# Modulation in pairs of features, with the projections dt, x 0 and x 1 interleaved

**Trace summary.** How to read it: one execution, slowest core, us unless ns; L and a number is a source line. 1 busy time by engine, 2 the same in 40 slices (tenths; PEclk the granted TensorE clock), 3 DMA queues, 4 the chain that set the end, 5 groups by cost and what they waited for, 6 DMA issues and landing times.

```text
span 397.8 us, 7559 instructions; the slowest of 8 cores (389.4 to 397.8 us)
## 1 busy us (share of the span) xinstructions
PE 336.3 (85%) x2862; PEld 274.1 (69%) x2862; DVE 231.3 (58%) x335; ACT 176.7 (44%) x239; POOL 101.6 (26%) x91
## 2 busy tenths in 40 slices
PE   1866788989995999999999599749539999999993
PEld 0723466867773766679886476439429999999992
DVE  2036564878777243154224413874969877869872
ACT  1413145515467233135522225241346789785741
POOL 1000485004464305350234335340901000000000
PEclk9975789999998799999999857957758999999997
DMA  7999999887989996996437943530914999999900
GB/s 173 315 330 349 310 333 257 310 302 234 331 261 302 316 339 218 320 309 255 143 111 223 257 130 91 179 154 5 367 52 126 358 320 339 343 344 332 405 30 30
DMA packets 18582, 98.49 MB, mean 248 GB/s; under 512 B 3735, under 2 KB 3996, under 8 KB 9076
## 3 DMA queue, kind: packets, MB, share of 16 engines
q1 hardware_dynamic: 12708, 79.98, 60.0%
q0 software_dynamic: 5840, 18.04, 14.7%
HBM read 96.87 MB, written 1.14 MB: 246 GB/s over the span
## 4 chain that ended last, share of the span: by engine, by line
PE 60%; DVE 14%; DMA 11%; issue 7%; ACT 4%; POOL 2%; SPq 1%; DVEq 1%; ACTq 0%; POOLq 0%
PE bank L546 27%; PE bank L538 8%; PE bank L539 8%; DMA ring<-in_weights 5%; PE bank L482 4%; DMA pages<-in_pages_k,idx 3%; DMA pages<-in_pages_v,idx 3%; ACT arena L828 2%; POOL pages L448 2%; DVE ring_r L329 2%; PE bank L656 2%; PE bank L567 2%; DVE arena L1392 2%; PE bank L745 1%; DVE arena L1408 1%
## 5 line engine op out<-in xcount | busy, mean ns | idle before, releaser
L546 PE MATMUL bank<-high_r,arena_r 128*72 128x256 f32 (+1 forms) x352 | 67.3, 293 | 2.6 <-DVE arena_r L1138 2.6
L546 PE MATMUL bank<-ring_r,arena_r 128*72 128x256 f32 (+1 forms) x216 | 62.7, 290 | 0.0
L538 PE MATMUL bank<-arena_r,high_r 128*128 128x260 f32 x224 | 59.7, 288 | 1.8 <-DVE ring_r L329 1.8
L539 PE MATMUL bank<-arena_r,high_r 128*128 128x260 f32 x224 | 58.4, 282 | 0.8 <-issue 0.8
L329 DVE TENSOR_TENSOR ring_r<-ring,high_r 128x2048 fp32r<-128x2048 f32 x19 | 47.0, 2481 | 15.8 <-ACT high_r L319 15.8
L448 POOL DMA_INDIRECT pages<-in_pages_k,idx x32 | 36.9, 1154 | 65.4 <-PE bank L656 58.5
L546 PE MATMUL bank<-pages_r,arena_r 128*72 128x256 f32 x288 | 52.0, 282 | 0.0
L319 ACT ACTIVATE high_r<-ring 128x2048 fp32r<-128x2048 f32 x22 | 41.7, 1905 | 21.7 <-PE bank L546 15.4
L546 PEld LDWEIGHTS bank<-high_r,arena_r 128*72 128x72 f32 (+1 forms) x352 | 48.0, 150 | 4.3 <-issue 4.3
L828 ACT ACTIVATE arena<-bank 128x260 f32<-128x260 f32 (+8 forms) x54 | 23.9, 474 | 58.1 <-PE bank L539 27.0
L538 PEld LDWEIGHTS bank<-arena_r,high_r 128*128 128x128 f32 x224 | 42.2, 188 | 7.8 <-issue 7.7
(11 more groups left out here) (257 smaller groups left out, 572.1 us busy)
## 6 DMA issues: line engine op xcount, KB each, us to landing
ring<-in_weights SPq DMA_DIRECT2D x56, 1024.0 KB
arena<-in_weights SPq DMA_DIRECT2D x12, 1024.0 KB, 10.1
vtk<-in_weights SPq DMA_DIRECT2D x4, 1024.0 KB
arena<-in_x_feat SPq DMA_DIRECT2D x2, 1040.0 KB, 9.4
arena<-in_gains SPq DMA_DIRECT2D x2, 288.0 KB
pages<-in_pages_k,idx POOLq DMA_INDIRECT x32
pages<-in_pages_v,idx POOLq DMA_INDIRECT x32
near<-bias_table POOLq DMA_DIRECT2D x2, 192.0 KB, 7.1
```

The source lines that it names most:

```text
L538: mm(b0[0:m, 0:HF], w_[:, f, c0:c0 + m], x[:, f, 0:HF], start=st, stop=en)
L539: ins = mm(b1[0:m, 0:HF], w_[:, f, c0:c0 + m], x[:, f, HF:T], start=st, stop=en)
L546: ins = mm(out, x_[:, f, m0:m0 + m], w_[:, j, :], start=start and j == 0 and k == 0, stop=stop and j == len(fs) - 1 and k == 2)
```

**Timings so far.**

| what | before |
|---|---|
| device time, median of 3 | 398.54 us (397.33 to 401.16) |
| the profiled execution | 399.38 us |
| its span, slowest core (core 5) | 397.8 us |
| PE busy | 336.3 us (85%) |
| DVE busy | 231.3 us (58%) |
| ACT busy | 176.7 us (44%) |
| DMA | 98.49 MB, mean 248 GB/s |

**Task.**

```python
def _modulation(c, w, b):
    m = (jax.nn.silu(c) @ w + b)[:, None, :]
    return jnp.split(m, 6, axis=-1)
...
    sh1, sc1, ga1, sh2, sc2, ga2 = mods
    B, T, _ = x.shape
    h = _rmsnorm(x, g_mix) * (1 + sc1) + sh1
    proj = h @ w_in
    q, k, v, z, xbc, dt_raw = jnp.split(proj, SPLITS, axis=-1)
...
    xbc_act, conv_state = _causal_conv(xbc, conv_prefix, conv_w, conv_b)
```

**Modification.** The first slots now come as `ada 0`, `ada 4`, the weights of x 0 and x 1, then `ada 1`, `ada 5`, `ada 2`, `ada 6`, `ada 3`, `ada 7`: each pair of `ada` slots is shift and scale of two features. After each pair VectorE and ScalarE make h for these two features, and TensorE adds them into dt, x 0 and x 1 at once, in six banks (0 to 3 of the pairs, and 5 and 7 for x 1). `ada 8`, `ada 9`, q and x 2 follow. The list MIDDLE changes further on too: the score products K 2 to K 7 stand later in it, K 7 directly before `new`, the score product of the new tokens.

```diff
 MIDDLE = [
-    ("dt", 0), ("x", 0), ("ada", 8), ("ada", 9), ("x", 1), ("own", "q"), ("mod", 4), ("dt_sum", 0), ("ada", 10), ("turn_q", 0), ("dt_sum", 1),
-    ("x", 2), ("ada", 11), ("K", 0), ("dt_sum", 2), ("x", 3), ("mod", 5), ("turn_t", 0), ("ada", 12), ("K", 1), ("ada", 13), ("x", 4), ("mod", 6),
-    ("ada", 14), ("K", 2), ("x", 5), ("ada", 15), ("conv", 5), ("K", 3), ("own", "C"), ("mod", 7), ("ada", 16), ("K", 4), ("ada", 17),
-    ("own", "z"), ("turn_c", 0), ("mod", 8), ("ada", 18), ("k", 0), ("ada", 19), ("K", 5), ("k", 1), ("mod", 9), ("ada", 20),
-    ("ada", 21), ("K", 6), ("k", 2), ("mod", 10), ("ada", 22), ("ada", 23), ("K", 7), ("k", 3), ("mod", 11), ("new", 0),
+    ("x", 0), ("x", 1), ("dt", 0), ("ada", 8), ("ada", 9), ("own", "q"), ("mod", 4), ("dt_sum", 0), ("ada", 10), ("turn_q", 0), ("dt_sum", 1),
+    ("x", 2), ("ada", 11), ("K", 0), ("dt_sum", 2), ("x", 3), ("mod", 5), ("turn_t", 0), ("ada", 12), ("K", 1),
+    ("ada", 13), ("x", 4), ("mod", 6), ("ada", 14), ("x", 5), ("conv", 5), ("K", 2), ("own", "C"), ("ada", 15), ("own", "z"), ("turn_c", 0), ("mod", 7),
+    ("ada", 16), ("K", 3), ("ada", 17), ("k", 0), ("mod", 8), ("ada", 18), ("K", 4), ("ada", 19), ("k", 1), ("mod", 9), ("ada", 20), ("K", 5),
+    ("ada", 21), ("k", 2), ("mod", 10), ("ada", 22), ("K", 6), ("ada", 23), ("k", 3), ("mod", 11), ("K", 7), ("new", 0),
...
-EARLY = (0, 1, 4, 5, 2, 3, 6, 7)
+EARLY = [("ada", 0), ("ada", 4), ("x", 0), ("ada", 1), ("ada", 5), ("ada", 2), ("ada", 6), ("ada", 3), ("ada", 7)]
...
-PROJ = [i for i in MIDDLE if i[0] in ("own", "x", "k", "v", "dt")]
+PROJ = [i for i in MIDDLE if i[0] in ("own", "x", "k", "v", "dt") and i != ("x", 1)]
...
+        def banks_of(item):
+
+            if item == ("x", 1):
+                return bk[5], bk[7], S("x1_sb")
+            i = PROJ.index(item)
+            return bk[2 * (i % 2)], bk[2 * (i % 2) + 1], S(f"proj_sb{i % 2}")
+
...
-                cols = slice(j % 2 * IT, (j % 2 + 1) * IT)
+                side = j // 4 if j < 8 else j % 2
+                cols = slice(side * IT, (side + 1) * IT)
...
-            for n, c in enumerate((0, 2, 1, 3)):
-                if n:
-                    pe.wait_ge(S("part_sb"), n)
-                ada(2 * c, False)
-                ada(2 * c + 1, False)
-                pe.wait_ge(S("part_sb"), n + 1)
-                for t in range(4):
-                    ins = mm(bk[6][:, (4 * c + t) * 2:(4 * c + t + 1) * 2], part[:, t * P:(t + 1) * P],
-                             cst[:, K_KS2:K_KS2 + 2], start=True, stop=True)
-                ins.then_inc(S("mod_ps"), 1)
...
+            def first_tile(item, w, c0, m, s):
+
+                b0, b1, _ = banks_of(item)
+                for f in (2 * s, 2 * s + 1):
+                    pe.wait_ge(S("h_low"), f + 1)
+                    for k, (w_, x) in enumerate(three(w, (hh, hl))):
+                        st, en = f == 0 and k == 0, f == KT - 1 and k == 2
+                        mm(b0[0:m, 0:HF], w_[:, f, c0:c0 + m], x[:, f, 0:HF], start=st, stop=en)
+                        ins = mm(b1[0:m, 0:HF], w_[:, f, c0:c0 + m], x[:, f, HF:T], start=st, stop=en)
+                return ins
+
+            def first_ada(s):
+
+                if s:
+                    pe.wait_ge(S("part_sb"), s)
+                ada(s, False)
+                ada(4 + s, False)
+
+            def first_mod(s):
+
+                pe.wait_ge(S("part_sb"), s + 1)
+                for t in range(4):
+                    ins = mm(bk[6][:, (4 * s + t) * 2:(4 * s + t + 1) * 2], part[:, t * P:(t + 1) * P],
+                             cst[:, K_KS2:K_KS2 + 2], start=True, stop=True)
+                ins.then_inc(S("mod_ps"), 1)
+
+            def first_dt(s):
+
+                pe.wait_ge(S("wdt_low"), 1)
+                w = [x[:, :].rearrange("p (k c) -> p k c", k=KT) for x in (wdt_h, wdt_l)]
+                return first_tile(("dt", 0), w, 0, SH, s)
+
+            def first_x(n, s):
+
+                return first_tile(("x", n), parts(pe, FIRST["x", 0]), n * P, P, s)
+
+            first_ada(0)
+            first_mod(0)
+            pe.wait_ge(S("table_ready"), 1)
+            pe.wait_ge(S("lam_exp"), 1)
+            for s in range(1, 4):
+                first_ada(s)
+                first_dt(s - 1)
+                first_mod(s)
+                first_x(0, s - 1)
+                first_x(1, s - 1)
+            first_x(0, 3).then_inc(S("even_ps"), 1)
+            first_x(1, 3).then_inc(used_sem[PLACE[FIRST["x", 1]]], 1)
+            first_dt(3).then_inc(S("dt_ps"), 1)
...
-                if f == KT // 2:
+                if f == 2:
                     split_high(act, WIDE[0])
-                if f % 4 == 0:
-                    act.wait_ge(S("mod1"), f // 4 + 1)
                 if f % 2 == 0:
+                    act.wait_ge(S("mod1"), f // 2 + 1)
...
+            v.wait_ge(S("rstd"), 1)
+            normed(0)
+            normed(1)
+            for s in range(4):
+                copy_part(4 + s, s)
+                fs = slice(2 * s, 2 * s + 2)
+                v.wait_ge(S("xn"), 2 * s + 2)
+                v.wait_ge(S("mod_ps"), s + 1)
+                for k in range(2):
+                    ts = slice(k * KT + 2 * s, k * KT + 2 * s + 2)
+                    L(v.tensor_tensor(modT[:, ts, :], bk[6][:, 8 * s + 4 * k:8 * s + 4 * k + 4].rearrange("p (t m) -> p t m", m=2),
+                                      bc(par[:, PC_BADA + k * KT + 2 * s:PC_BADA + k * KT + 2 * s + 2].unsqueeze(2), [P, 2, 2]), ALU.add))
+                L(v.tensor_scalar(g1[:, fs, :], modT[:, KT + 2 * s:KT + 2 * s + 2, :], 1.0, None, ALU.add))
+                v.tensor_tensor(g1[:, fs, :], g1[:, fs, :], bc(par[:, PC_GMIX + 2 * s:PC_GMIX + 2 * s + 2].unsqueeze(2), [P, 2, 2]), ALU.mult)\
+                    .then_inc(S("mod1"), 1)
+                v.wait_ge(S("mod1"), s + 1)
+                for f in (2 * s, 2 * s + 1):
                     if f % 2 == 1:
                         step.up(v.tensor_scalar(xT[:, f, 0:TP], xT[:, f, 0:TP], g1[:, f, 0:1], modT[:, f, 0:1], ALU.mult, ALU.add))
                         v.wait_ge(step.sem, step.n)
                     v.tensor_scalar(xT[:, f, TP:T], xT[:, f, TP:T], g1[:, f, 1:2], modT[:, f, 1:2], ALU.mult, ALU.add)\
                         .then_inc(S("h_modulated"), 1)
-                if f >= 1:
-                    v.wait_ge(S("h_high"), f)
-                    v.tensor_tensor(hl[:, f - 1, :], xT[:, f - 1, :], hh[:, f - 1, :], ALU.subtract).then_inc(S("h_low"), 1)
+                for f in (2 * s, 2 * s + 1):
+                    v.wait_ge(S("h_high"), f + 1)
+                    v.tensor_tensor(hl[:, f, :], xT[:, f, :], hh[:, f, :], ALU.subtract).then_inc(S("h_low"), 1)
+                if s < 2:
+                    normed(s + 2)
...
+                    projected(pe, ("x", 1))
```

More of the change, by code:

```diff
@@ L115 @@
 STREAM, FIRST, WIDE = [], {}, []
-for item_ in [("ada", j) for j in EARLY] + MIDDLE + TAIL:
+for item_ in EARLY + [i for i in MIDDLE if i not in EARLY] + TAIL:
     FIRST[item_] = len(STREAM) if slots_of(item_) else len(STREAM) - 1
@@ L134 @@
 SPARE = SLOTS + 3
-ORDER = [("ada", j) for j in EARLY] + MIDDLE + MIXERS + TAIL
+ORDER = EARLY + MIDDLE + MIXERS + TAIL
 def last_item(n):
@@ L360, in computed @@
                 used(eng, FIRST[item] + max(len(slots_of(item)) - 1, 0))
+        def banks_of(item):
[3 more added lines that the diff above has]
+            return bk[2 * (i % 2)], bk[2 * (i % 2) + 1], S(f"proj_sb{i % 2}")
         def projected(eng, item):
-            i = PROJ.index(item)
-            eng.wait_ge(S(f"proj_sb{i % 2}"), i // 2 + 1)
+            eng.wait_ge(banks_of(item)[2], 1 if item == ("x", 1) else PROJ.index(item) // 2 + 1)
         def turned(eng, item):
@@ L508, in _ @@
             pe.wait_ge(S("bank4_zero"), 1)
-            for n, c in enumerate((0, 2, 1, 3)):
-                if n:
-                    pe.wait_ge(S("part_sb"), n)
-                ada(2 * c, False)
-                ada(2 * c + 1, False)
-                pe.wait_ge(S("part_sb"), n + 1)
-                for t in range(4):
-                    ins = mm(bk[6][:, (4 * c + t) * 2:(4 * c + t + 1) * 2], part[:, t * P:(t + 1) * P],
-                             cst[:, K_KS2:K_KS2 + 2], start=True, stop=True)
-                ins.then_inc(S("mod_ps"), 1)
             def pair(item):
                 n = PROJ.index(item)
-                if n >= 2:
-                    pe.wait_ge(S(f"proj_sb{n % 2}"), n // 2)
+                pe.wait_ge(S(f"proj_sb{n % 2}"), n // 2)
                 return bk[2 * (n % 2)], bk[2 * (n % 2) + 1]
@@ L533, in feat_tile @@
                 for f in range(KT):
-                    if item == MIDDLE[0]:
-                        pe.wait_ge(S("h_low"), f + 1)
                     for k, (w_, x) in enumerate(three(w, (hh, hl))):
@@ L591, in _ @@
                         ins.then_inc(used_sem[PLACE[s]], 1)
+                elif item in (("x", 0), ("x", 1)):
+                    pass
```

(23 more changed lines are left out.)

**Effect.** The edit cost 2.2% of the run time.

The changed kernel took 408.88 us (median of 4 runs, 406.87 to 414.53) against 399.62 us before (4 runs, 397.33 to 401.16): a ratio of 1.022 with a 95% interval of 1.013 to 1.031. The forecast was 394.5 us, 388 to 400.5.

A forecast was written before the change was run, and what follows sets the result against it. The weight stream was taken to set the pace up to about 70 us, then a nearly full TensorE, with VectorE next. 8 - 3 - 1 = 4 us gained gave 394.5 us, between 388 and 400.5.

The forecast's parts named there:

- TensorE to have finished x 1 some 8 us earlier, the two waits together: Before x 1's end, dt, x 0 and x 1 work fills TensorE's waits for modulation-sum copies and h: 5.9 + 2.4 = 8.3 us.
- about as late as before: Early part: the last modulation slot lands one slot later, h ends hardly later, with only a quarter of three projections left.
- I take back 3 us: In front of q: VectorE, the next limit, must empty x 0 and x 1, run taps, make q's low parts; 3 us lost.
- already waited for such a low part: At q, before the change: q was said to wait already for a low part from VectorE; no separate size given.
- work that starts earlier is not stopped by the stream at once: From 70 to 100 us: TensorE nearly full, DMA at 0.83 and 0.81, so the weight stream would not immediately stop earlier work.
- K 7 directly before `new`: 1 us more: At the end of the later list: TensorE waits for K 7's copy and maximum, 1 us lost.
- The stall for key pages I leave as it is: TensorE's 3.8 us wait for key pages was taken as unchanged, adding nothing to the forecast.
- the sum: Whole kernel: 8 us gained, 3 us and 1 us given back, leaving 4 us gained.
- The counter-case: VectorE's queue returns all 8 us before x 2, later page loads double the 3.8 us stall: 403 us; slower-by-over-1% chance 0.14.

**Why the prediction was wrong.**

The main cause of the slowdown is not in the interleaved projections. It lies in two things that the diff moved along with them. First, the first eight key-page loads moved forward by 12 us (from 50 to 38 us), because GpSimd issues them right behind the low part of x 0's weights, which now arrive third. There they met the chain of modulation, where TensorE, VectorE and ScalarE hand over to each other every few us, and on the four cores of one die VectorE waited 5.6 to 8.0 us for a release from TensorE, which came 2.9 to 5.9 us after TensorE was done (0.2 us on the other die). Holding only these loads back until the last modulation slot had been used brought the changed kernel from 408.9 to 399.7 us, which is from 2.2% to 0.6% over the kernel before. Second, the new order of the later list: alone in the old kernel it cost 0.7% (400.9 us), with a 6.6 us wait before z on every core. With both undone and the interleaving kept, the time was 397.06 us, 0.3% under that before (ratio 0.997, interval 0.9935 to 1.001).

Point by point, with the start of `mod 4`, the item right behind q, as a common mark:

- "TensorE to have finished x 1 some 8 us earlier, the two waits together" (for copies of the modulation sums, and for the low part of h): on a core without the stall the direction was right, the working only in part. On core 4 dt, x 0, x 1, `ada 8` and `ada 9` were done at about 65.0 us; before, the same five were done at 71.0 us. The windows of core 4 from 20 us to these points (length, busy PE, PEld, DVE, ACT, POOL, PEclk, DMA, GB/s), before and after:

```profile
20.00:71.02 51.02, 40.86 (x349) 26.53 (x348) 29.27 (x55) 16.89 (x21) 18.46 (x20) 0.77 1.00 319
```

```profile
20.00:65.01 45.01, 36.74 (x353) 26.32 (x351) 26.70 (x60) 14.04 (x18) 18.21 (x20) 0.92 0.98 320
```

TensorE's idle time fell only from 10.2 to 8.3 us; the other 4.1 of the 6 us came from the same work at a granted clock of 0.92 instead of 0.77, which the forecast did not have. (Mean of the eight cores before, and of the four without the stall after: idle 10.2 and 6.9 us, busy 41.0 and 38.2 us.) The two waits did not vanish: 6.6 and 1.8 us before on core 4, 4.3 and 1.2 us after, and a wait of 2.8 us for GpSimd's low part of x 0's weights is new. Nor did h end "about as late as before": 58 to 59 us on these cores, against 54 to 57 us. On the stalled die the five were done at 69.3 to 73.2 us, against 70 to 72 us before, and nothing was left.

- "I take back 3 us" for VectorE in front of q: too little. On core 4 all 6 us were gone at mod 4 (77.5 us against 76.7 before). TensorE's waits there, kernel after:

```profile
PE bank L589 <- DVE ring_r L329: 2.6, 1, 2.6
PE bank L653 <- DVE part L1132: 2.4, 1, 2.4
```

q waited 2.6 us for its first low part (L589); behind that pause the granted clock was 0.64 from 67.58 to 72 us, and q took 7.5 us instead of 5.8; then mod 4 waited 2.4 us (L653) for the copy of `ada 9`'s sums, since x 1 now stands ahead of `ada 9` and VectorE makes that copy behind q's low parts and x 1's taps. Before, none of these waits was there on any core: q had not "already waited for such a low part", as the forecast read from the chain of work that ended last, where VectorE's low part is followed by VectorE's own work. q's second slot had not even arrived when ScalarE was ready: it waited 2.4 us for it. So "work that starts earlier is not stopped by the stream at once" was also wrong: on core 4 DMA stood at 0.98 to 1.01 from 65 to 80 us, and q's place in the stream had not changed. With the page loads held back and the old later list, mod 4 came 0.7 us earlier than before on the mean of all cores (76.1 against 76.8 us).

- "K 7 directly before `new`: 1 us more": right, 1.4 us on every core.
- "The stall for key pages I leave as it is": the stall itself, 0 to 4.2 us before K 4, went away. But the rest of the new list was not priced. C now stands directly behind x 5 and K 2, with one `ada` slot before z, while VectorE and ScalarE are still at the convolution of x 5. Moving z alone further back only moved that wait to the next item that needs VectorE (9.5 us before mod 7, 413.6 us). That the K products had been TensorE's spare work in this place fits both runs, but was not tested alone.
- The step that failed: the sum had no term for what else the diff moved, GpSimd's queue behind x 0 (a stall of 5.6 to 8.0 us on one die) and the items around C (6.6 us before z on every core). Its own two terms, 8 us gained and 3 us given back, measured about 6 and 6 us on a core without the stall. The counter-case had the right sign and the right suspects by name (VectorE's queue, page loads), but took the loads to come later, and named 403 us.

What stays open is by what the page loads hold up the releases, and why of one die only. Which die it is seems to go with the chip and not with the kernel: it was die 1 in the four kernels measured on one chip and die 0 in the two measured on another. Holding the loads back did not remove the stall either: it then came between 58 and 67 us, and cost less because q had a wait there to absorb it. Putting the loads forward in the old kernel gave the long wait on one core of eight, and GpSimd's work beside VectorE hid what else it cost. So it is shown that the loads' place decides what the stall costs the new chain, not that loads there would stall any kernel.

**What to carry to other kernels.**

When a weight slot moves forward in a stream, follow every queue in which something stands behind its use: here the gathers of another stage moved forward with it, into the stretch where the engines wait for each other most often. Bulk loads belong beside long runs of independent matmuls, where a late release costs less. Before items that need no VectorE are taken out of a stretch, look how far VectorE lags there; they may be what hides the lag.

**What the runs showed of the hardware.**

- While GpSimd issued eight indirect loads and small loads behind them, releases came late on the cores of one die: VectorE's copy started 2.9 to 5.9 us after TensorE had ended `ada 6`, on the other die 0.2 us after it (4.3 to 5.8 and 0.2 us in two other profiled executions). In that time some of TensorE's matmuls on core 3 started 0.6 to 1.5 us apart, instead of 0.12 us on core 4. It was die 0 in the first of these executions and die 1 in the two others, and at mod 4 the lagging die was 2.9, 5.6 and 5.3 us behind the other. With the loads at 55 us the gaps came between 58 and 67 us. No packet of an instruction queue moved between 38 and 52 us on core 3, so late code was not the reason there.
- A VectorE operation beside a GpSimd one on 128x2048 elements ended 0.03 to 0.6 us after it: 5.75 us in place of 0.7, and so on every core where the two met.
- With the projections moved into TensorE's gaps, its granted clock on core 4 was 0.92 instead of 0.77 from 20 us to their end, and the same work took 36.7 us instead of 40.9.
- Behind the 6.6 us pause before z, TensorE's granted clock was 0.66 for 10 us, a mix of its two levels (1.2 and 2.4 GHz); z took 7.9 us (133.45 to 141.35), and 6.0 us before (132.94 to 138.98).
